# Column sums of the modulation vectors, moved in part into the feed-forward steps

**Profiler page.** The page is one execution under the profiler, slowest core; times in us unless marked ns, Lnnn a source line. Parts: engine busy times, 40 slices in busy tenths (PEclk is TensorE's granted clock), DMA queues, the critical chain, the costliest instruction groups (busy, mean ns, idle before and its releaser), DMA issues.

```text
span 2481.0 us, 34519 instructions
## 1 busy us (share of the span) xinstructions
PE 2330.2 (94%) x13618; PEld 2057.3 (83%) x13618; DVE 1507.9 (61%) x2766; ACT 971.0 (39%) x1533; POOL 34.1 (1%) x37
## 2 busy tenths in 40 slices
PE   8899999999999899999987999999988898989998
PEld 6688988888989788978866888888888888859997
DVE  6879986779985455554344533653454555456665
ACT  5554444655444533232224322222343434234343
POOL 0000000000000000000000000000001000000000
PEclk9899999999999999999978999999988999989999
DMA  5247854347863211123210333333231214305553
GB/s 187 91 147 242 271 188 144 108 150 242 272 191 115 77 35 35 35 61 96 83 34 1 94 97 99 94 93 102 71 94 42 60 53 146 109 1 162 178 180 109
DMA packets 177241, 284.65 MB, mean 115 GB/s; under 512 B 9461, under 2 KB 66933, under 8 KB 176825
## 3 DMA queue, kind: packets, MB, share of 16 engines
q1 hardware_dynamic: 174976, 276.60, 36.1%
q10 hardware_dynamic: 2104, 5.85, 0.6%
HBM read 281.37 MB, written 1.05 MB: 114 GB/s over the span
## 4 chain that ended last, share of the span: by engine, by line
PE 77%; DVE 12%; ACT 4%; DVEq 3%; issue 2%; DMA 1%; ACTq 0%; SPq 0%
PE bank L1841 20%; PE bank L1843 20%; PE bank L1842 20%; DVE WLO L914 3%; PE bank L2281 2%; PE bank L2218 2%; PE bank L2219 2%; PE bank L2046 1%; PE bank L2462 1%; PE bank L2482 1%; DVEq L1330 1%; DMA RAW<-in_e_w_in 1%; DVE ARENA L1327 1%; PE bank L2305 1%; ACT WHI L464 1%
## 5 line engine op out<-in xcount | busy, mean ns | idle before, releaser
L914 DVE TENSOR_TENSOR WLO<-RAW,WHI 128x1024 fp32r<-128x1024 f32 (+2 forms) x500 | 582.6, 1172 | 524.1 <-ACT WHI L464 510.8
L464 ACT ACTIVATE WHI<-RAW 128x1024 fp32r<-128x1024 f32 (+2 forms) x500 | 506.8, 1016 | 909.4 <-PE bank L1843 872.7
L1841 PE MATMUL bank<-ATH,WHI 128*128 128x256 f32 (+1 forms) x2032 | 661.3, 325 | 8.1 <-DVE ARENA L1467 2.1
L1842 PE MATMUL bank<-ATL,WHI 128*128 128x256 f32 (+1 forms) x2032 | 654.6, 322 | 0.0
L1843 PE MATMUL bank<-ATH,WLO 128*128 128x256 f32 (+1 forms) x2032 | 654.4, 322 | 0.0
L1841 PEld LDWEIGHTS bank<-ATH,WHI 128*128 128x128 f32 x2032 | 389.8, 192 | 41.4 <-DVE ARENA L1572 2.2
L1843 PEld LDWEIGHTS bank<-ATH,WLO 128*128 128x128 f32 x2032 | 389.7, 192 | 28.5
L1842 PEld LDWEIGHTS bank<-ATL,WHI 128*128 128x128 f32 x2032 | 389.9, 192 | 28.0
L1841 PE MATMUL bank<-WHI,ATH 128*128 128x512 f32 (+2 forms) x996 | 359.2, 361 | 9.3 <-DVE WLO L914 6.1
L1842 PE MATMUL bank<-WLO,ATH 128*128 128x512 f32 (+2 forms) x996 | 354.3, 356 | 0.0
L1843 PE MATMUL bank<-WHI,ATL 128*128 128x512 f32 (+2 forms) x996 | 354.1, 356 | 0.0
(11 more groups left out here) (281 smaller groups left out, 2588.2 us busy)
## 6 DMA issues: line engine op xcount, KB each, us to landing
RAW<-in_w_in SPq DMA_DIRECT2D x192, 512.0 KB, 3.6
RAW<-in_w_ff SPq DMA_DIRECT2D x128, 512.0 KB, 4.8
ARENA<-in_w_ada SPq DMA_DIRECT2D x64, 384.0 KB, 4.9
RAW<-in_o_w_in SPq DMA_DIRECT2D x24, 512.0 KB, 3.9
RAW<-in_e_w_in SPq DMA_DIRECT2D x16, 512.0 KB, 5.3
RAW<-in_w_ple_gate SPq DMA_DIRECT2D x16, 512.0 KB, 3.9
RAW<-in_w_br_gla SPq DMA_DIRECT2D x16, 512.0 KB, 3.5
RAW<-in_w_br_attn SPq DMA_DIRECT2D x16, 512.0 KB, 3.5
```

The lines of the kernel that those rows point to most:

```text
L464: nc.scalar.activation(WHI[:, slot, 0:n], RAW[:, slot, 0:n], ACT.Copy).then_inc(hi_split, 1)
L914: V.tensor_tensor(WLO[:, slot, 0:n], RAW[:, slot, 0:n], WHI[:, slot, 0:n], ALU.subtract).then_inc(lo_split, 1)
L1841: mm(o, ah, bh, start=start, stop=False, skip_group_check=free)
L1842: mm(o, ah, bl, start=False, stop=False, skip_group_check=free)
```

**Old kernel.**

- time, median of 3 (us): 2478.5 (2477.41 to 2485.49)
- profiled execution: its own time, span (us): 2482.81, 2481.0
- mean granted TensorE clock: 0.954
- busy TensorE / VectorE / ScalarE: 94% / 61% / 39%
- chain that ended last: TensorE / VectorE / ScalarE: 77% / 12% / 4%
- L2046, the sums: records, busy (us), mean (ns): 192, 36.8, 329
- L2046, share of the chain: 1%
- L1327, the multiply-adds: records, busy (us), mean (ns): 224, 127.9, 612

**Reference program.**

```python
# first block, layer i
u = jax.nn.relu(rms_norm(h, ff_norm[i]) @ w_ff1[i])      # 1024 -> 4096
h = h + (u * u) @ w_ff2[i]                               # 4096 -> 1024
g = jax.nn.sigmoid(rms_norm(h, ple_norm[i]) @ w_ple_gate[i])
h = h + g * (p[i] @ w_ple_proj[i])
...
# second block, layer l: every vector has 3 * 1024 elements
mod_l = jax.nn.silu(c) @ w_ada[l] + b_ada[l]
mod_c = jax.nn.silu(c_ctx) @ w_ada[l] + b_ada[l]
sh_l, sc_l, gt_l = jnp.split(mod_l[:, None, :], 3, axis=-1)
h_l = _rmsnorm(x, g_pre[l]) * (1.0 + sc_l) + sh_l
```

**Change tried.** The sums of a feed-forward step's 768 columns (12 one-column matmuls) are made in the next step, inside its second column product (the one whose `j` is 1 for ScalarE), after its third slot. They are written to elements 256 to 267 of bank 3, whose first 256 the product is using. ScalarE copies them into MOD before it takes the fourth quarter of that product. The last step's sums stay where all were, in bank 0; VectorE adds the bias in two pieces. The wait for the constants moves up.

```diff
+MOD_STEP = 2 * ADA_W // P
 ...
@@ ScalarE, relu(j, base)
                             act.wait_ge(gemm_step, base + 4 * (SLOTS - 1) + c + 1)
+                            if j == 1 and c == 3 and T.i:
+                                nc.scalar.activation(MOD[:, layer, (T.i - 1) * MOD_STEP:T.i * MOD_STEP, :],
+                                                     bank[c][:, S:S + 2 * MOD_STEP].rearrange("p (n v) -> p n v", v=2), ACT.Copy)
                             nc.scalar.activation(RELU[:, c, :], bank[c][:, 0:S], ACT.Relu).then_inc(bank_free[c], 1)
@@ VectorE
-                V.tensor_tensor(MOD[:, layer, :, :], bank[0][:, 0:6 * KC].rearrange("p (c v) -> p c v", v=2),
-                                b_ada.to_broadcast([P, 3 * KC, 2]), ALU.add).then_inc(bank_free[0], 1)
+                late = (FF_STEPS - 1) * MOD_STEP
+                V.tensor_tensor(MOD[:, layer, 0:late, :], MOD[:, layer, 0:late, :], b_ada[:, 0:late, :].to_broadcast([P, late, 2]), ALU.add)
+                V.tensor_tensor(MOD[:, layer, late:3 * KC, :], bank[0][:, 0:2 * MOD_STEP].rearrange("p (c v) -> p c v", v=2),
+                                b_ada[:, late:3 * KC, :].to_broadcast([P, MOD_STEP, 2]), ALU.add).then_inc(bank_free[0], 1)
@@ TensorE
+                def step_sums(i):
+                    def work():
+                        pe.wait_ge(ada_used, (layer + 1) * ADA_BUFS + (layer * FF_STEPS + i + 1) * 2 * SLOTS)
+                        for n in range(MOD_STEP):
+                            for v in range(2):
+                                at = (i * MOD_STEP + n) * P
+                                mm(bank[3][:, S + 2 * n + v:S + 2 * n + v + 1], ACC[v][:, at:at + P], cst("ones")[:, 0:1],
+                                   start=False, stop=False, skip_group_check=True)
+                    return work
+
+                pe.wait_ge(const_in, 16)
                 for i in range(FF_STEPS):
                     cols_block(first, after={0: turn_second} if i == 0 else {})
-                    cols_block(first)
+                    cols_block(first, after={2: step_sums(i - 1)} if i else {})
 ...
                 def modulation(v):
-                    for n in range(3 * KC):
-                        last = mm(bank[0][:, 2 * n + v:2 * n + v + 1], ACC[v][:, n * P:(n + 1) * P], cst("ones")[:, 0:1], start=True, stop=True)
+                    for n in range(MOD_STEP):
+                        at = ((FF_STEPS - 1) * MOD_STEP + n) * P
+                        last = mm(bank[0][:, 2 * n + v:2 * n + v + 1], ACC[v][:, at:at + P], cst("ones")[:, 0:1], start=True, stop=True)
                     return last
 ...
-                pe.wait_ge(const_in, 16)
                 pe.wait_ge(ada_acc, T.next(ada_acc))
```

**Outcome.** The kernel needs nearly the same time, 0.48% less.

| | before | after |
|---|---|---|
| time, median (us) | 2478.5 | 2467.51 (2466.11 to 2471.01, 7 runs) |
| ratio to before | | 0.9952, 95% interval 0.9941 to 0.9963 |
| profiled execution: its own time, span (us) | 2482.81, 2481.0 | 2467.99, 2466.2 |
| mean granted TensorE clock | 0.954 | 0.955 |

The kernel is 11.0 us faster (0.5%). The forecast was 2459.5 us, with a range of 2451 to 2470 us: the way is right and the time is inside the range, but the gain is little more than half of the 19 us forecast.

A forecast was written before the change was run, and what follows sets the result against it. The modulation sums, on the chain of waits in both layers' tails, were taken to set the end: 41 - 14.6 - 3 - 1.5 = 22 us gained, shaded to 19, so 2459.5 us from 2478.5, range 2451 to 2470.

The forecast's parts named there:

- The tail before: Both layers' tails: modulation sums plus a 2.2 us cost to products behind them, 20.5 us a layer, 41 us in both.
- A burst of 24 records costs 2.1 us: Tail and feed-forward steps: 24 records at 11 to 12 records per us of full clock take 2.1 us.
- Clock falls behind the bursts cost 1.5 us: Falls single bursts still provoke: 1.5 us on average, since falls came 2.1 to 4 us after such sums began.
- Steps 1 and 2 pay in full, step 3 pays 1 us: Feed-forward steps: TensorE leads until step 3, so 2.1 us each; VectorE leads step 3, 1 us.
- Layer 1 waits 3 us for a split: Layer 1's tail: split ready 15.9 us after the sums start, TensorE wants it earlier; 3 us of new idle time.
- 3 us shaded for things unseen: Whole kernel: the summed gain of 22 us shaded to 19 for delays not seen.

**Why the gain came out at 11 us, where 19 were forecast.**

In each layer the change turns one run of 96 matmul records (the sums) in the tail, which is the stretch from the sums to the end of the products behind them, into four bursts of 24: three in the feed-forward steps, between wide matmuls of 256 columns, and one left in the tail, ahead of wide matmuls of 512.

**The main cause of the gain is time at half clock that no longer occurs.** Over the feed-forward steps and the tails of both layers the change takes 11.6 us off in the profiles and 11.0 us off in the medians. TensorE's busy time there falls from 407.6 to 395.2 us, by 12.4. Its time at half clock falls from 41.0 to 17.1 us, and half of the difference is 12.0 us. Taken to full clock, its work is the same, 387.1 and 386.7 us. To move three quarters of the sums from one place where TensorE is the limit to another where it is the limit has saved almost nothing by itself: TensorE's idle time is 3.7 us before and 4.5 us after.

**That the place alone doesn't do it was shown by runs.** With the sums of the steps left out, the kernel took 2454.2 us, 13 us less than the changed one, and the steps were back at 169.8 and 169.1 us from 176.4 and 176.5: but for 1.6 us a layer the bursts aren't hidden under VectorE. With the same 72 records of a layer in the same place but in one burst, the kernel took 2474.6 us, and half of the gain was gone; in layer 0 the burst ran 12.02 us in place of three times 2.6, with 13.7 us at half clock in place of 3.4. With all the sums left in the tail but cut into four bursts with twelve wide products between two of them, the clock fell with each, 34.1 us in all, and the time was that of the kernel before, 2480.1 us. So for bursts of 24 records it took both, the cut and the long stretches of other products between them (over 40 us here), and even then two of the six bursts in the steps had a fall. The bursts in the tail stand between wider matmuls than those in the steps, so how long the stretch between two bursts has to be isn't measured by these two kernels. With each burst of the steps cut into three of 8 records, 3.75 us from one start to the next, there was none in the profiled execution. The Trainium skill, page "TensorE: Matmul & The Clock Gate", section "Part 1: The HAM clock gate (the "warmup" mystery)", says that the clock is set by how busy the engine has been just before; the busy time of the trace doesn't bear that out: TensorE was busy for all of the 2.3 us of one-column sums before the clock fell, just as under the wide products ahead of them at full clock and under those behind which it came back.

Step by step:

- *The tail before: the sums and what they cost the products behind them come to 20.5 us a layer.* Right: the sums stood on the chain of waits with 18.10 and 18.35 us, and the products behind them took 0.43 us in place of 0.23 until the clock came back. (That the time at half clock is also 20.5 and 20.3 us is another sum, which happens to come out alike: it leaves out the first 2 us of the sums and counts the products in full.)
- *A burst of 24 records costs 2.1 us.* Too small. It takes 2.57 us on the chain, 0.107 us for each record. The forecast had divided by the 11 to 12 records that a slice of 1 us shows, but a record that reaches over the edge is counted in both slices, and records overlap. With eight bursts that is 4 us of the shortfall.
- *Clock falls behind the bursts cost 1.5 us.* This step failed most. There were five, each 3.4 us at half clock, so 1.7 us each and 8.5 us in all: behind the burst of step 1 (the second of the four, numbered from 0) and behind the tail burst in each layer, and one after the new idle time. The forecast took the delay seen before (2.1 to 4 us from the first record to the fall) to mean that a burst of 2.1 us ends in time. In layer 0 the clock fell at 234.3 us, 2.4 us into the first burst (231.95 us, 2.62 us long), and stayed down for the products behind it. This is 7 us of the shortfall.
- *Steps 1 and 2 pay in full, step 3 pays 1 us.* The mechanism is right. TensorE waited 1.9 us in a layer's steps before and 0.3 us after, so 1.6 us of the three bursts fell into idle time. The steps grew by 7.4 and 7.6 us where 5.2 were forecast, which is the size of the bursts and one fall, less the time that was idle.
- *Layer 1 waits 3 us for a split that VectorE makes behind its work on the context (the context chain).* Right, 2.9 us. The clock fall behind this wait, another 1.7 us, was not foreseen. With the scale moved out of the way the wait went and layer 1's stretch was 4.6 us shorter in the trace, but the median of the kernel, 2468.9 us, showed none of it; that stays open. Put at nothing was a wait of 0.5 us for VectorE (L963) behind the burst left in the tail, in each layer.
- *3 us shaded for things unseen.* 7 us for falls and 4 us for the size of the burst come to 11, and the sum ahead of the shading was 22 us where 11.6 us were measured in the profiles. Nothing else of size is left to explain. The shading had no cause behind it; that it brought the forecast nearer is luck. The time fell in the range because the range was wide enough for a gain of half the sum.

Not settled is why the burst that stands in the second feed-forward step had a fall in both layers and those in the third and fourth had none, in the trace of the change and in that with the context's scale moved. The products around all six are alike. With each burst cut into three, none of the eighteen pieces had one. The falls were counted in one profiled execution of each kernel, and the mean clock of the change's seven executions runs from 0.954 to 0.960 (0.955 in the profiled one), so their number may differ from one to the next.

**What to carry to other kernels.**

When work is moved between two stages that are both limited by TensorE, count only what changes in its clock and in its waits: take the busy time less half of the time at half clock, before and after, and if the two agree, only time of the clock and of waits was gained. Price a burst of small matmuls by its length on the chain, not by records in a slice, and add a fall of the clock behind it until a trace shows otherwise. A chain that starts inside a tail that you shorten, like a load that a part of it releases, keeps its own length, and what was covered turns into a wait.

**What the runs showed of the hardware.**

- TensorE at 100% busy time had its clock halved under one-column float32 matmuls alone: 2.3 and 2.0 us into the two runs of 96 records, 3.3 us into a burst of 72. A record took 0.107 us at full clock.
- A burst of only 2.6 us can cost another 1.7 us behind it: the fall comes at its end, lasts 3.4 us, and the products behind the burst pay for it.
- The same mixture, six wide products and twelve one-column records in turn, ran at full clock in one layer and at half clock for 41 us in the other, in one execution, and the whole kernel had two times, about 2473 and 2491 us.
